# Two expert pairs per token gather, blocks of columns in neighbourhood attention, half-size overflow units and a split first load

**Profiler page.** The page is one execution under the profiler, slowest core; times in us unless marked ns, Lnnn a source line. Parts: engine busy times, 40 slices in busy tenths (PEclk is TensorE's granted clock), DMA queues, the critical chain, the costliest instruction groups (busy, mean ns, idle before and its releaser), DMA issues.

```text
span 1127.5 us, 17047 instructions
## 1 busy us (share of the span) xinstructions
PE 1092.5 (97%) x6839; PEld 780.0 (69%) x6839; DVE 553.2 (49%) x1016; ACT 371.4 (33%) x710; POOL 111.7 (10%) x93
## 2 busy tenths in 40 slices
PE   5999999999999999999999999999999999999997
PEld 5988889999964444444569988899999744444443
DVE  4486876444563333332264778674435533333333
ACT  5465554323431111111154655633234411111112
POOL 2142230010000000000023322210100000000000
PEclk9999999999999999999999999999999999999999
DMA  9894333337669999999768542343376789999991
GB/s 307 236 343 150 133 130 113 112 113 262 284 277 397 428 430 426 427 426 428 286 204 262 169 150 93 136 147 112 101 252 262 320 344 428 428 428 425 427 428 54
DMA packets 80270, 306.60 MB, mean 272 GB/s; under 512 B 20560, under 2 KB 30880, under 8 KB 67392
## 3 DMA queue, kind: packets, MB, share of 16 engines
q1 hardware_dynamic: 78624, 303.31, 69.1%
q0 software_dynamic: 992, 1.16, 0.6%
q10 hardware_dynamic: 576, 1.05, 0.3%
HBM read 304.87 MB, written 2.95 MB: 273 GB/s over the span
## 4 chain that ended last, share of the span: by engine, by line
PE 87%; DVE 6%; ACT 3%; issue 2%; DMA 1%; SPq 0%; DVEq 0%; ACTq 0%
PE bank L718 29%; PE bank L965 20%; PE bank L993 10%; PE bank L941 6%; PE bank L871 6%; PE bank L892 3%; PE bank L802 2%; PE bank L1007 1%; PE bank L897 1%; PE bank L962 1%; PE bank L1009 1%; DMA ring<-in_w_in 1%; ACT w_hi L1103 1%; DVE sm L1457 1%; PE bank L773 1%
## 5 line engine op out<-in xcount | busy, mean ns | idle before, releaser
L1378 DVE TENSOR_TENSOR w_lo<-ring,w_hi 128x1024 fp32r<-128x1024 f32 x148 | 185.6, 1271 | 173.9 <-ACT w_hi L1103 173.1
L718 PE MATMUL bank<-xn_hi,w_hi 128*128 128x256 f32 x832 | 210.9, 291 | 3.7 <-ACT w_hi L1103 3.3
L1103 ACT ACTIVATE w_hi<-ring 128x1024 fp32r<-128x1024 f32 x148 | 154.0, 1055 | 159.6 <-PE bank L718 145.8
L718 PE MATMUL bank<-xn_lo,w_hi 128*128 128x256 f32 x832 | 205.5, 284 | 0.0
L965 PE MATMUL bank<-ring,zone_p 128*64 128x512 f32 x640 | 183.6, 594 | 0.0
L718 PEld LDWEIGHTS bank<-xn_hi,w_hi 128*128 128x128 f32 x832 | 160.2, 193 | 10.0 <-ACT w_hi L1103 3.7
L718 PEld LDWEIGHTS bank<-xn_lo,w_hi 128*128 128x128 f32 x832 | 160.6, 193 | 0.2
L965 PE MATMUL bank<-early,zone_p 128*64 128x512 f32 x384 | 126.8, 594 | 1.6 <-DVE zone_p L1625 1.6
L965 PEld LDWEIGHTS bank<-ring,zone_p 128*64 128x64 f32 x640 | 57.2, 137 | 89.3 <-issue 89.3
L718 PE MATMUL bank<-xn_hi,w_lo 128*128 128x256 f32 x832 | 117.5, 284 | 0.0
L718 PEld LDWEIGHTS bank<-xn_hi,w_lo 128*128 128x128 f32 x832 | 108.1, 193 | 0.0
(11 more groups left out here) (239 smaller groups left out, 1539.9 us busy)
## 6 DMA issues: line engine op xcount, KB each, us to landing
ring<-in_w SPq DMA_DIRECT2D x62, 2048.0 KB, 18.5
early<-in_w SPq DMA_DIRECT2D x37, 2048.0 KB, 18.2
ring<-in_w_in SPq DMA_DIRECT2D x32, 2048.0 KB, 8.7
ring<-in_w_o SPq DMA_DIRECT2D x8, 1024.0 KB, 8.2
ring<-in_w_pa SPq DMA_DIRECT2D x2, 2048.0 KB, 7.8
ring<-in_w_pb SPq DMA_DIRECT2D x2, 2048.0 KB, 7.7
zone_b<-copies SPq DMA_DIRECT2D x48, 64.0 KB, 2.9
ring<-in_w_pc SPq DMA_DIRECT2D x2, 1024.0 KB, 4.9
```

Source lines behind the costliest of these rows:

```text
L718: last = pe.matmul(o, lhs, rhs, start=(first and k == ks[0] and w is w_h and x_ is xn_hi3), stop=(done and low == 1 and k == ks[-1]))
L1103: nc.scalar.activation(part_of(w_hi, n, half), weights_of(n, half), ACT.Copy).then_inc(S["hi_s"], 1)
L1378: V.tensor_tensor(part_of(w_lo, n, half), weights_of(n, half), part_of(w_hi, n, half).bitcast(F32), ALU.subtract).then_inc(S["lo_v"], 1)
```

**Old kernel.**

- median of 3 runs: 1130.83 us (1130.15 to 1131.99)
- profiled execution: 1129.7 us, span 1127.5 us
- TensorE clock granted: 0.999 of full
- PE busy: 1092.5 us, 97% of the span
- DVE, ACT, POOL busy: 553.2, 371.4, 111.7 us
- moved by DMA: 306.60 MB, mean 272 GB/s
- chain that ended last: PE 87%, DVE 6%, ACT 3%, issue 2%, DMA 1%

**Computes.**

```python
def neighbourhood_attention(q, k, v, rpb):          # 8 heads of 64; 4 rows of 64 columns
    # each query sees all 4 rows, and 16 columns (clipped at the edges) around its own
    s = einsum(q, k) * dh ** -0.5 + bias[dr, dc]     # outside the 16 columns: -1e30
    return softmax(s) @ v

def hierarchical_moe(xn, wg, bg, we, be, w1, w3, w2):
    g_sel = argmax(xn @ wg + bg)                     # one of 4 groups
    top_v, top_i = top_k(e_logits[g_sel], 2)         # two of its 4 experts
    combine = one_hot(eid, 16) * softmax(top_v) * g_prob[g_sel]
    for e in range(16):
        h = silu(xn @ w1[e]) * (xn @ w3[e])          # 1024 -> 512
        out += combine[:, e:e+1] * (h @ w2[e])       # 512 -> 1024
    return out

for l in range(2):
    h = h + hybrid_mixer(rmsnorm(h, norm_mix[l]), ...)
    h = h + hierarchical_moe(rmsnorm(h, norm_ffn[l]), ...)
return rmsnorm(h, norm_final)
```

**Modification.** Tokens are held in another order, the left half of every row first, so that the four column blocks of 16 queries need either one half of the keys or both: neighbourhood attention then works on 384 columns instead of 512. The bias is read from differently laid out copies. The residual is split into a high and a low fp32r part while it is made, the gather takes 256 slots (two pairs of experts) with four fp32r matmuls per block of channels, and the norm's factor is gathered with the same selection and multiplied in by VectorE afterwards. A gather thus stands in every second unit. Overflow units hold 64 slots; each half of the array does half of the hidden width. The first weight load is issued as two halves. The final gain is loaded by SyncE. The output rows and all tables follow the order of the tokens.

```diff
+def token_order():
+    return np.arange(T).reshape(ROWS, TT, GRID_W // TT).transpose(1, 0, 2).reshape(-1)
+def block_tokens(b):
+    return token_order().reshape(TT, ROWS, 2, Q_COLS)[b // 2, :, b % 2, :].reshape(-1)
...
+    keys = order.reshape(TT, P)
+    outer = np.concatenate([ok[block_tokens(0)][:, keys[0]], ok[block_tokens(3)][:, keys[1]]])
+    inner = ok[np.concatenate([block_tokens(1), block_tokens(2)])][:, order]
...
             for n in range(4):
-                load(n, 0)
+                if n == 0:
+                    for half, signal in enumerate((S["first_in"], landed[0])):
+                        cols = slice(T * half, T * half + T)
+                        sp.dma_start(ring_view(0, KD, 512)[:, :, cols],
+                                     w_in[0, :, cols].rearrange("(k p) n -> p k n", p=P)).then_inc(signal, 16)
+                else:
+                    load(n, 0)
                 if 1 <= n <= DEPTH:
...
+            pool.wait_ge(S["first_in"], 16)
...
+                    if kind == "out":
+                        pool.wait_ge(S["h_hi_s"], l * 4 + n + 1)
+                        nc.gpsimd.tensor_tensor(quarter(xh_parts[1], n), quarter_rows(n),
+                                                quarter(xh_parts[0], n).bitcast(F32), ALU.subtract).then_inc(S["h_lo_p"], 1)
+                pool.wait_ge(S["rstd_v"], l + 1)
+                wide = rstd.unsqueeze(2).broadcast_to([P, TT, P])
+                nc.gpsimd.tensor_copy(rs_rows[:, 0, :, :], wide).then_inc(S["rs_p"], 1)
+                pool.wait_ge(S["rs_p"], l * 2 + 1)
+                nc.gpsimd.tensor_tensor(rs_rows[:, 1, :, :], wide, rs_rows[:, 0, :, :].bitcast(F32),
+                                        ALU.subtract).then_inc(S["rs_p"], 1)
...
+                        def block_scores(tile):
+                            for m in range(2):
+                                rows = slice(m * DH, m * DH + DH)
+                                pe.matmul(bank[2 + m][:, P:A_KEYS], q_of["A"][rows, tile, DH:3 * DH],
+                                          k_of["A"][rows, tile, :], start=True, stop=True)
+                            for hp, b in enumerate((0, 3)):
+                                for m in range(2):
+                                    rows = slice(m * DH, m * DH + DH)
+                                    last = pe.matmul(bank[2 + m][hp * DH:hp * DH + DH, 0:P],
+                                                     q_of["A"][rows, tile, b * DH:b * DH + DH],
+                                                     k_of["A"][rows, tile, hp * P:hp * P + P], start=True, stop=True)
+                                    if hp == 1:
+                                        last.then_inc(S["score_pe"], 1)
...
+                            if br == "A":
+                                for at in range(0, A_KEYS, P):
+                                    last = pe.transpose(o[:, at:at + P], probA[:, slot_p, at:at + P], ident)
+                                last.then_inc(S["turn_pe"], 1)
+                                continue
...
-                                    last = pe.matmul(o[m * DH:m * DH + DH, 0:T], v_of["A"][:, kt, hd * DH:hd * DH + DH],
-                                                     probT[hd % 4][:, kt, :], start=(kt == 0), stop=(kt == TT - 1))
+                                    pe.matmul(o[m * DH:m * DH + DH, DH:3 * DH], v_of["A"][:, kt, hd * DH:hd * DH + DH],
+                                              turnedA[hd % 4][:, P + kt * P:2 * P + kt * P], start=(kt == 0), stop=(kt == TT - 1))
+                            for hp, b in enumerate((0, 3)):
+                                for m in range(2):
+                                    hd = 2 * n + m
+                                    last = pe.matmul(o[m * DH:m * DH + DH, b * DH:b * DH + DH],
+                                                     v_of["A"][:, hp, hd * DH:hd * DH + DH],
+                                                     turnedA[hd % 4][:, hp * DH:hp * DH + DH], start=True, stop=True)
...
-                def gather(g, b, free=None):
-                    if b == 0:
+                def gather(g, step, free=None):
+                    if step == 0:
                         pe.wait_ge(S["m_sel_v"], g + 1)
-                    if free is None:
-                        pe.wait_ge(S["xh_s"], l * 2 + 2)
-                    else:
-                        free(b)
-                    for c in range(4 * b, 4 * b + 4):
-                        for tt in range(TT):
-                            last = pe.matmul(bank[b][:, (c % 4) * P:(c % 4) * P + P], xh3[:, tt, c * P:c * P + P],
-                                             sel[:, tt, :], start=(tt == 0), stop=(tt == TT - 1))
+                    if step >= 2:
+                        pe.wait_ge(S["m_xgT_v"], g * 4 + step - 1)
+                    elif free is not None:
+                        free(step)
+                    if step == 0:
+                        if free is None:
+                            pe.wait_ge(S["h_lo_p"], l * 4 + 4)
+                            pe.wait_ge(S["rs_p"], l * 2 + 2)
+                        for part in range(2):
+                            for tt in range(TT):
+                                last = pe.matmul(bank[6][:, 0:T], rs_rows[:, part, tt, :], sel[tt][:, :],
+                                                 start=(part == 0 and tt == 0), stop=(part == 1 and tt == TT - 1))
+                        last.then_inc(S["m_rs"], 1)
+                    for c in (2 * step, 2 * step + 1):
+                        for part in range(2):
+                            for tt in range(TT):
+                                last = pe.matmul(bank[step % 2][:, (c % 2) * T:(c % 2) * T + T],
+                                                 xh_parts[part][:, tt, c * P:c * P + P], sel[tt][:, :],
+                                                 start=(part == 0 and tt == 0), stop=(part == 1 and tt == TT - 1))
                     last.then_inc(S["m_xt"], 1)
...
-                def hidden(which, u):
+                def hidden(which, u, rows_out=None):
                     w = tiles_of(u, which, KD)
                     o = bank[4 + which]
                     for k in range(KD):
+                        if rows_out is not None and k % 2 == 0:
+                            pe.wait_ge(S["m_xgT_v"], rows_out * 4 + k // 2 + 1)
+                        tokens = xgT[k // 4][:, k % 4, :]
                         if u is None:
-                            last = pe.matmul(o[:, :], xgT[:, k, :], w[0][:, k, :], start=(k == 0), stop=(k == KD - 1))
+                            for i in range(2):
+                                part = w[0][:, k, :].rearrange("p (d f) -> p d f", f=KF)[:, :, 2 * i:2 * i + 2]
+                                last = pe.matmul(o[i * CAP:i * CAP + CAP, 0:T], tokens[:, i * CAP:i * CAP + CAP], part,
+                                                 start=(k == 0), stop=(k == KD - 1))
                         else:
                             for i in range(2):
-                                last = pe.matmul(o[i * CAP:i * CAP + CAP, :], xgT[:, k, i * CAP:i * CAP + CAP],
+                                at = (2 * (u % 2) + i) * CAP
+                                last = pe.matmul(o[i * CAP:i * CAP + CAP, :], tokens[:, at:at + CAP],
                                                  w[i][:, k, :], start=(k == 0), stop=(k == KD - 1))
                     last.then_inc(S["m_h"], 1)
...
                     for dh in range(2):
-                        for f in range(KF):
+                        for f in range(2 if u is None else KF):
                             if u is None:
-                                last = pe.matmul(bank[6 + dh][:, :], hT[:, f, :], w[0][:, f, dh * 512:dh * 512 + 512],
-                                                 start=(f == 0), stop=(f == KF - 1))
+                                for i in range(2):
+                                    last = pe.matmul(bank[6 + dh][i * CAP:i * CAP + CAP, :], hT[:, f, i * CAP:i * CAP + CAP],
+                                                     w[0][:, 2 * i + f, dh * 512:dh * 512 + 512],
+                                                     start=(f == 0), stop=(f == 1))
...
                 def unit(r, u):
-                    pe.wait_ge(S["m_xgT_v"], r * 2 + l * 2 + 2)
                     if u == 0:
                         pe.wait_ge(S["pos_v"], l + 1)
                     else:
                         pe.wait_ge(S["m_hid_v"], r)
-                    hidden(0, u)
+                    if u is None or u % 2 == 0 and u > 0:
+                        pe.wait_ge(S["m_xgT_v"], pe.snap(groups) * 4)
+                    hidden(0, u, pe.snap(done_groups) if u == 0 else None)
                     if u != 0:
-                        put_back()
+                        put_back(u is not None and u % 2 == 1 and u > 1)
                     hidden(1, u)
+                    gathers = u is None or u % 2 == 1
```

(137 more changed lines are left out.)

210 lines of the change are left out of this document (120 added, 90 removed).

**Forecast.** TensorE was taken as the bound, its matmuls gapless through the expert stage. Savings of 10 (gathering), 10 (overflow), 6 (attention) and 1 (start) sum to 27 us, less 1 for small waits: 1105 us, range 1098 to 1118.

**Outcome.** Run time stayed within half a per cent, up by 0.39%.

The changed kernel takes 1135.14 us (1133.47 to 1137.07, nine runs) against 1130.29 us before (nine runs taken with them): a ratio of 1.0039, 95% interval 1.003 to 1.0048, so it is slower by 0.4%. 1105 us was forecast, with a range of 1098 to 1118.

What follows compares the result with a forecast made beforehand.

Steps and rivals of the forecast that it cites:

- The split first load: Start of the kernel: the first projection begins about 1 us sooner; ScalarE is busy with the tokens until shortly before.
- Net of gathering: Expert stage: shared gathers save 26 us; uncovered waits return 13 us and first gathers 3 us, leaving 10 us less.
- The new gather: Expert stage: one gather per pair of units, 36 matmuls with 256 columns, takes 4.3 us; eleven make 47 us.
- The two waits that the even units lost cover for: VectorE's hidden-row product, 1.06 us, and ScalarE's copy, 0.60 us: some 1.7 us in each of eight even units, 13 us back.
- The stretch from the choice of experts to the first hidden projection: A layer's first gather now waits for VectorE between its steps: about 1.5 us more a layer, 3 us.
- Overflow unit: Layer 0's one overflow unit halves two 7 us projections and its 6.88 us output product: 10 us less.
- Neighbourhood attention: Scores, turns and value products on 384 instead of 512 columns save a quarter: about 3 us a layer, 6 us in all.
- The strongest way to the other side: Unhidden weight loads make a gather matmul 0.2 us instead of 0.12, adding 32 us over eleven gathers, ending at 1137 us.
- Weight transfers: Expert weight transfers could cap the gain, but they now land some 10 us ahead of use.

**Why the prediction was wrong.**

The prediction went 30 us wrong and to the other side. The main cause of the measured outcome is the transfers of tokens and outputs, which the sum left at nothing: that is the step that failed. To bring the tokens into their new order the change reads and writes them as 4 groups of 32 rows with gaps. The stores so described kept only 0.26 of the DMA engines busy and moved 97 GB/s, and during the token loads it was 0.25 and 99 GB/s. The kernel before moved 328 and 355 GB/s there, with 128 plain rows. The first projection started at 25.1 instead of 16.6 us, and the end came 12.5 instead of 3.1 us after the last product: some 18 us together. Issued as one transfer per grid row, with 32 as the outermost count, the same changed kernel took 1126.9 us for the loads alone and 1121.3 us for loads and stores, against 1135.1; and the kernel before with nothing but its stores in 4 separated groups took 1140.4 us against 1131.1. With tokens and outputs described as 4 groups back to back, without gaps, the kernel before took 1131.2 us: they ran like 128 rows. By the Trainium skill ("DMA: Bandwidth & Descriptors", section "Rules for kernel authors") an outermost dimension of fewer than 16 confines the transfer to as many engines; the quarter measured here agrees.

The transfers explain the side and not the whole miss. With both put right the change gains 9.5 us, and 1121.3 us is still above the top of the range, 1118: the second step that failed is what the sharing of the gather was thought to leave, 10 us, which measured 1.6.

Point by point, what was forecast against what the two traces show:

- Token loads and tables at the start, nothing in the sum: they landed 6 to 10 us later. The split first load was to start the first projection about 1 us sooner; it started 8.5 us later. With the token loads per grid row it started at 16.4 us, and at 17.2 with loads and stores so, against 16.6, so the forecast 1 us did not show there either. While the loads were slow the split helped: with the first load whole again the kernel took 1139.7 us.
- The stores at the end, nothing in the sum: 9.4 us.
- Net of gathering, 10 us less: the sign was right, the size not, it came to 1.6 us (1.9 less in layer 0 up to the overflow unit, 0.3 more in layer 1). The new gather was priced nearly right, 4.5 us against 4.3; the old one was taken at 3.85, as the first of a layer, and was 3.77 within the units. The two waits that the even units lost cover for cost 2.2 us a unit instead of 1.7: 1.04 us of VectorE's product, 0.61 of ScalarE's copy, 0.4 of signals between them, and an output product of 7.09 instead of 7.02 us. The stretch from the choice of experts to the first hidden projection grew by 1.8 and 2.4 us instead of 1.5. A gather that serves one unit only, like the one ahead of the overflow unit, is longer than before as well (4.5 against 3.8 us). And the clock took about 2 us in layer 1, below. That TensorE really stands still in the even units was shown by putting 7.7 us of useless matmuls into six of the eight, with loads and stores per grid row: 1122.7 us against 1121.3.
- Overflow unit, 10 us less: held, 8.9 us. The products halved as foreseen (3.62, 3.77 and 3.61 us for 7.06, 6.87 and 6.88), one such unit was enough, and its gather grew by 0.9 (3.6 to 4.5).
- Neighbourhood attention, 6 us less: it came to 3.8 us, 1.9 a layer. A quarter off the columns is not a quarter off the time: the scores of the middle blocks went from 1.06 to 0.63 us, but those of the outer blocks, four matmuls on 64-query pieces, cost 0.38 us.
- Not in the sum: the output projection's stretch grew by about 1.3 us a layer. ScalarE now also makes the high part of the residual there (1.14 to 1.21 us a quarter), and its copy for the router, for which TensorE waits 0.9 us, comes behind it.

Added up: 8.9 at the start - 3.8 (attention) + 2.6 (output projection) - 1.6 (gathering) - 8.9 (overflow unit) + 9.4 at the end = 6.6 us, the difference of the spans. The strongest way to the other side was named as weight loads of the gather that are not hidden; that did not happen (0.12 us a matmul), and the forecast's 0.95 for faster rested on the arithmetic alone.

Weight transfers did not cap the gain: TensorE waited for no expert weights in the changed kernel.

**What to carry to other kernels.**

When a change reorders rows of a tensor, price the first load and the last store first: their time is bare, with nothing under it. Keep a large count as the outermost dimension of a transfer: 128 and 32 rows kept 15 to 17 packets under way most of the time here, 4 separated groups kept 4, and counts between were not measured. And compare the DMA busy share with the time of a packet: a share of 0.26 with packets as fast as before (84 ns for 2 KB) means few engines, not slow memory. When work is taken out from between two waits, add to the sum what it hid, with the signals; here more than two thirds of the saving went back.

**What the runs showed of the hardware beyond that.**

A small transfer behind a badly spread one waits with it: the tables (446 KB, described as 128 rows) took 14.3 us from issue to landing behind the token loads in 4 groups, and 3.7 us behind the same loads per grid row. SyncE itself was held up: it took 14.25 us to issue the two halves of the first weights behind them, against 1.12 us for the first two weight loads of the kernel before. Between 16 and 18 us, while it was still at this, the DMA engines were busy for 0.11 only.

Splitting such a transfer has a price in issue time: sixteen stores kept ScalarE's queue busy for 7.6 us, and moved 134 GB/s with the DMA engines busy for 0.52.

The granted clock fell in places where it had not before. Windows of the changed kernel:

```profile
25.00:30.00 5.00, 4.89 (x23) 4.89 (x24) 4.72 (x5) 2.99 (x4) 0.00 (x0) 0.50 1.07 331
...
892.00:896.00 4.00, 4.00 (x25) 4.00 (x25) 3.21 (x13) 1.67 (x2) 0.00 (x0) 0.66 0.02 6
...
1076.00:1080.00 4.00, 4.00 (x14) 1.07 (x12) 0.01 (x1) 0.04 (x1) 0.00 (x0) 0.62 1.03 434
```

Each follows a stretch in which TensorE stood still in part (2.32 of 5 us busy, 1.95 of 4, 2.12 of 4). A share between 0.50 and 1 mixes the two levels, 1.2 and 2.4 GHz. The first gather of layer 1, from 891.2 us on, took 6.3 us, against 5.7 for that of layer 0 at full clock with a wait of 0.9 us in it; at 1075.64 us an output product took 8.76 us instead of 7.09. The dip in the last even unit was there with the loads alone per grid row (8.73 us) and absent with loads and stores so (7.09 us), and nowhere in the other seven even units of these three profiles, which wait as long. With the first weight load whole again the dip stood in the last even unit of layer 0 instead (8.72 us) and was absent in layer 1. So it is not the wait alone, and what decides it stays open.
